# A decoder block on eight cores: the opening reordered (input part first, both heads per part, norm sum, third gate, banks)

## The edit

- The first input part (`x_raw`, k = 0) is loaded ahead of the first weights. The first piece of unit 0 is 512 columns instead of 1024, and the host lays unit 0 out by part, both heads side by side: the piece holds parts 0 and 1 of both heads.
- TensorE runs heads 0 and 1 alternately from part 0 on. VectorE makes `X_lo` of part 0 ahead of the low half of the first weights; ScalarE does the like, and begins with an activation of one column of `ones`.
- The matmul with ones for the norm's sum comes after two parts of head 2 instead of four.
- VectorE reads the third gate (`gate_out(2)`) ahead of the two decays instead of after them.
- The `i` tiles go to banks 2, 3, 4, 5 instead of 4, 5, 2, 3, their start waits for two gates read instead of three, and the third is waited for at the third tile. The own projections go to banks 3 and 2 instead of 5 and 4, and the waits of the `v` tiles on the gates' read-out move to tiles 2 and 3.

```diff
@@ -98,6 +98,7 @@
 C_IDENT, C_NEGM, C_MASK = 0, 128, 256
 C_ALL = C_MASK + (LEVELS + 1) * P
 X_PARTS = [(0, 1), (1, 2), (2, 4), (4, 6), (6, 8)]
+FIRST = D // 2
 X_PART_OF = (0, 1, 2, 2, 3, 3, 4, 4)
 
 SEMS = """
@@ -259,11 +260,12 @@
 
             sp.dma_start(vec[:], vecs).then_inc(sem["vec_in"], 16)
 
-            sp.dma_start(raw[0][:, 0:D], weights[0, :, 0:D]).then_inc(sem["first_in"], 16)
             for i, (k0, k1) in enumerate(X_PARTS):
                 sp.dma_start(x_raw[:, k0:k1], xT[:, k0:k1]).then_inc(x_in[i], 16)
+                if i == 0:
+                    sp.dma_start(raw[0][:, 0:FIRST], weights[0, :, 0:FIRST]).then_inc(sem["first_in"], 16)
                 if i == 1:
-                    sp.dma_start(raw[0][:, D:], weights[0, :, D:]).then_inc(raw_in[0], 16)
+                    sp.dma_start(raw[0][:, FIRST:], weights[0, :, FIRST:]).then_inc(raw_in[0], 16)
             load(1)
             for u in range(2, UNITS):
                 v = previous_user(RAW_SLOT, u)
@@ -322,7 +324,8 @@
                 for k in range(k0, k1):
                     if ready:
                         pe.wait_ge(sem[ready], k + 1)
-                    wh, wl = (w[s][:, (c * KT + k) * P:(c * KT + k + 1) * P] for w in (W_hi, W_lo))
+                    at_ = 2 * k + c if u == U_F else c * KT + k
+                    wh, wl = (w[s][:, at_ * P:(at_ + 1) * P] for w in (W_hi, W_lo))
                     for n, (w, a) in enumerate(((wh, hi), (wh, lo), (wl, hi))):
                         for bank, cols in dest:
                             mm = pe.matmul(bank, w, a[:, k, cols], start=(k == 0 and n == 0), stop=(k == KT - 1 and n == 2),
@@ -355,7 +358,7 @@
                 mm.then_inc(sem[name], 1)
 
             F_BANK = (0, 2, 4, 0)
-            TILE_BANK = (4, 5, 2, 3)
+            I_BANK, V_BANK = (2, 3, 4, 5), (4, 5, 2, 3)
             halves = lambda b: [(ps[:, b, :], slice(0, HALF)), (ps[:, b + 1, :], slice(HALF, T))]
 
 
@@ -368,23 +371,22 @@
 
             pe.wait_ge(sem["hi_first"], 1)
             pe.wait_ge(sem["lo_first"], 1)
-            first_forget(0, 0, 2)
-            begin(U_F)
-            first_forget(1, 0, 2)
-            for k in range(2, KT):
+            for k in range(KT):
+                if k == 2:
+                    begin(U_F)
                 for h in range(2):
                     mm = first_forget(h, k, k + 1)
                     if k == KT - 1:
                         tick(mm, f"f{h}")
 
             begin(U_F + 1)
-            forget(2, 0, 4)
+            forget(2, 0, 2)
             pe.wait_ge(sem["x_sq"], KT - 1)
             pe.wait_ge(sem["ones_made"], 1)
             for c in range(2):
                 mm = pe.matmul(ps[:, 6 + c, :], ones[:], SQ[:, c * HALF:(c + 1) * HALF], start=True, stop=True)
             mm.then_inc(sem["norm0_pe"], 1)
-            tick(forget(2, 4, KT), "f2")
+            tick(forget(2, 2, KT), "f2")
             pe.wait_ge(sem["r_ready"], 1)
             for t in range(8):
                 mm = pe.matmul(ps[:, 6, t:t + 1], SQ[:, t * P:(t + 1) * P], ones[:, 0:1], start=True, stop=True)
@@ -416,9 +418,11 @@
                             t = 4 * quad + i
                             if part == 0 and quad:
                                 pe.wait_ge(sem[f"{name}_left"], i + 1)
-                            elif name == "v" and t == 1:
-                                pe.wait_ge(sem["gate_left"], 4)
-                            mm = rows(u + part, window(X_hi, t), window(X_lo, t), 4 * part, ps[:, TILE_BANK[i], :],
+                            elif name == "v" and part == 0 and t >= 2:
+                                pe.wait_ge(sem["gate_left"], t + 1)
+                            elif name == "i" and part == 0 and t == 2:
+                                pe.wait_ge(sem["f_left"], 3)
+                            mm = rows(u + part, window(X_hi, t), window(X_lo, t), 4 * part, ps[:, (I_BANK if name == "i" else V_BANK)[i], :],
                                       part == 0, part == 1)
                             if part == 1:
                                 tick(mm, f"{name}{t}")
@@ -429,7 +433,7 @@
                                 step()
 
 
-            pe.wait_ge(sem["f_left"], 3)
+            pe.wait_ge(sem["f_left"], 2)
             token_tiles("i", U_I, {0: lambda: turn_keys(0), 1: lambda: turn_keys(1), 5: lambda: turn_keys(2), 7: lambda: turn_keys(3)})
 
 
@@ -443,7 +447,7 @@
                         pe.wait_ge(sem["q_left"], b - 1)
                     else:
                         pe.wait_ge(sem["gate_left"], b - 4)
-                tick(rows(u, window(X_hi, 0), window(X_lo, 0), 4 * (u % 2), ps[:, 5 - b % 2, :], u % 2 == 0, u % 2 == 1), f"u{u}")
+                tick(rows(u, window(X_hi, 0), window(X_lo, 0), 4 * (u % 2), ps[:, 3 - b % 2, :], u % 2 == 0, u % 2 == 1), f"u{u}")
 
             own_unit(4)
 
@@ -503,7 +507,6 @@
                 pe.wait_ge(sem["qb_ready"], 2)
                 turn(1, ytok, 4, "yaT_pe")
 
-            pe.wait_ge(sem["gate_left"], 3)
             pe.wait_ge(sem["i_left"], 8)
             pe.wait_ge(sem["qT_ready"], 1)
             token_tiles("v", U_V, {**{2 + lev: lambda lev=lev: level_scores(lev) for lev in range(LEVELS + 1)},
@@ -841,9 +844,17 @@
 
             dve.memset(ones[:], 1.0).then_inc(sem["ones_made"], 1)
 
+            def input_lo(k):
+
+                dve.wait_ge(sem["x_hi"], k + 1)
+                dve.scalar_tensor_tensor(X_lo[:, k], x_raw[:, k], vec[:, V_MIX + k:V_MIX + k + 1], X_hi[:, k].bitcast(F32),
+                                         ALU.mult, ALU.subtract).then_inc(sem["x_lo"], 1)
+
+            dve.wait_ge(sem["vec_in"], 16)
+            input_lo(0)
             dve.wait_ge(sem["hi_first"], 1)
-            dve.tensor_tensor(W_lo[0][:, 0:D], raw[0][:, 0:D], W_hi[0][:, 0:D].bitcast(F32), ALU.subtract).then_inc(sem["lo_first"], 1)
-            dve.wait_ge(sem["vec_in"], 16)
+            dve.tensor_tensor(W_lo[0][:, 0:FIRST], raw[0][:, 0:FIRST], W_hi[0][:, 0:FIRST].bitcast(F32), ALU.subtract)\
+               .then_inc(sem["lo_first"], 1)
             l0, l1 = vec[:, V_LB0:V_LB0 + 4], vec[:, V_LB1:V_LB1 + 4]
             link(dve.tensor_tensor(lb[:, 0], l0, l1, ALU.max))
             link(dve.tensor_tensor(lb[:, 1], l0, lb[:, 0], ALU.subtract))
@@ -856,13 +867,12 @@
                     dve.wait_ge(sem["x_sq"], n - 1)
                 dve.tensor_tensor(SQ[:], sq[0][:] if n == 1 else SQ[:], sq[n % 4][:], ALU.add).then_inc(sem["x_sq"], 1)
 
-            for k in range(KT):
-                dve.wait_ge(sem["x_hi"], k + 1)
-                dve.scalar_tensor_tensor(X_lo[:, k], x_raw[:, k], vec[:, V_MIX + k:V_MIX + k + 1], X_hi[:, k].bitcast(F32),
-                                         ALU.mult, ALU.subtract).then_inc(sem["x_lo"], 1)
+            for k in range(1, KT):
+                input_lo(k)
                 if k == 1:
                     hi_made(dve, 0)
-                    dve.tensor_tensor(W_lo[0][:, D:], raw[0][:, D:], W_hi[0][:, D:].bitcast(F32), ALU.subtract).then_inc(sem["lo_dve"], 1)
+                    dve.tensor_tensor(W_lo[0][:, FIRST:], raw[0][:, FIRST:], W_hi[0][:, FIRST:].bitcast(F32), ALU.subtract)\
+                       .then_inc(sem["lo_dve"], 1)
                 if k >= 4:
                     add_square(k - 3)
             split_hi(1)
@@ -913,11 +923,11 @@
             split_lo(2)
             gate_and_key(0)
             gate_and_key(1)
+            gate_out(2)
             decay(0)
             decay(1)
             decayed_key(0)
             decayed_key(1)
-            gate_out(2)
             gate_out(3)
             split_hi(3)
             split_lo(3)
@@ -939,18 +949,18 @@
             dve.tensor_copy(St[:], ps[:, 0, :]).then_inc(sem["S_left"], 1)
             split_lo(7)
             part_done(5)
-            dve.tensor_scalar(qbtok[:], ps[:, 5, :], r_own, 0.125, ALU.mult, ALU.mult).then_inc(sem["q_left"], 1)
+            dve.tensor_scalar(qbtok[:], ps[:, 3, :], r_own, 0.125, ALU.mult, ALU.mult).then_inc(sem["q_left"], 1)
             split_lo(8)
             split_lo(9)
             part_done(7)
 
             dve.wait_ge(sem["sig_q"], 1)
-            dve.scalar_tensor_tensor(qtok[:], ps[:, 4, :], r_own, sigq[:], ALU.mult, ALU.mult).then_inc(sem["q_left"], 1)
+            dve.scalar_tensor_tensor(qtok[:], ps[:, 2, :], r_own, sigq[:], ALU.mult, ALU.mult).then_inc(sem["q_left"], 1)
             split_lo(10)
             split_lo(11)
             part_done(9)
             dve.wait_ge(sem["sig_g"], 1)
-            dve.scalar_tensor_tensor(sg[:], ps[:, 5, :], r_own, sigg[:], ALU.mult, ALU.mult).then_inc(sem["q_left"], 1)
+            dve.scalar_tensor_tensor(sg[:], ps[:, 3, :], r_own, sigg[:], ALU.mult, ALU.mult).then_inc(sem["q_left"], 1)
             split_lo(12)
             dve.wait_ge(sem["qaT_pe"], 1)
             dve.tensor_copy(qT[:], ps[:, 7, :]).then_inc(sem["qT_ready"], 1)
@@ -1312,8 +1322,8 @@
                 act.wait_ge(sem["linear_done"], TICK[name])
 
```

(20 more changed lines are left out.)

## What the kernel has to compute

```python
def rms_norm(x, gain):
    return x * lax.rsqrt(jnp.mean(x * x, axis=-1, keepdims=True) + EPS) * gain

def hgrn2_mixer(q, f_pre, i, g, lb, norm_gain):      # 4 heads of 128
    f = lb + (1.0 - lb) * jax.nn.sigmoid(f_pre)
    k = 1.0 - f
    log_f = jnp.log(f)
    ...
    # along the tokens: S = decay * S + k * i ; o = q * S

def reference(x, mem, ...):
    h = rms_norm(x, g_mix)                           # x: 1024 tokens x 1024
    q_a, f_a, i_a, o_a, q_b, k_b, v_b = jnp.split(h @ w_in, IN_OFFSETS, axis=-1)   # 7 x 512 columns
    y_a = hgrn2_mixer(q_a, f_a, i_a, o_a, lb, g_hgrn)
    y_b = stick_breaking_mixer(q_b, k_b, v_b)
    gate_a, gate_b = jnp.split(jax.nn.sigmoid(h @ w_gate), 2, axis=-1)
    x = x + (gate_a * (y_a @ w_proj_a) + gate_b * (y_b @ w_proj_b)) @ w_out
    x = x + cross_attention(rms_norm(x, g_xattn), rms_norm(mem, g_mem), w_xq, w_xkv, w_xo)
    x = x + swiglu(rms_norm(x, g_ffn), w_ffn_in, w_ffn_out)
    return rms_norm(x, g_final)
```

## The kernel as it stood

| | |
|---|---|
| time, median of 3 runs | 534.22 us (533.63 to 534.48) |
| the profiled execution's own time | 535.14 us |
| span of its slowest core (core 4) | 533.4 us; the eight cores 521.8 to 533.4 |
| TensorE (PE) busy | 497.0 us, 93% |
| VectorE (DVE) busy | 342.9 us, 64% |
| ScalarE (ACT) busy | 283.3 us, 53% |
| DMA | 90.72 MB, mean 170 GB/s |
| chain that ended last | PE 76%, DVE 11%, ACT 6%, issue 5%, DMA 2% |

### One profiled run, no edit

The page is one execution under the profiler, slowest core; times in us unless marked ns, Lnnn a source line. Parts: engine busy times, 40 slices in busy tenths (PEclk is TensorE's granted clock), DMA queues, the critical chain, the costliest instruction groups (busy, mean ns, idle before and its releaser), DMA issues.

```text
span 533.4 us, 6029 instructions; the slowest of 8 cores (521.8 to 533.4 us)
## 1 busy us (share of the span) xinstructions
PE 497.0 (93%) x2368; PEld 416.9 (78%) x2368; DVE 342.9 (64%) x344; ACT 283.3 (53%) x318; POOL 0.2 (0%) x4
## 2 busy tenths in 40 slices
PE   0999899999999999999969969999999989999995
PEld 0787688888888888877968969877788768888884
DVE  1793974235876536567944593699763688778783
ACT  3845454344674213755431541686665796666753
POOL 0000000000000000000000000000000000000000
PEclk9999989999889999999997977888998978888999
DMA  7960420625953004020201397589974799999201
GB/s 203 336 221 0 159 79 1 237 80 165 308 194 122 0 1 154 6 79 0 80 15 65 106 316 288 176 257 315 329 249 174 230 323 347 339 348 346 117 1 40
DMA packets 13564, 90.72 MB, mean 170 GB/s; under 512 B 1632, under 2 KB 1888, under 8 KB 3040
## 3 DMA queue, kind: packets, MB, share of 16 engines
q1 hardware_dynamic: 12816, 88.63, 49.6%
q10 hardware_dynamic: 720, 1.70, 1.1%
HBM read 89.81 MB, written 0.52 MB: 169 GB/s over the span
## 4 chain that ended last, share of the span: by engine, by line
PE 76%; DVE 11%; ACT 6%; issue 5%; DMA 2%; SPq 0%; ACTq 0%; DVEq 0%
PE ps L341 45%; PE ps L328 13%; PE ps L786 6%; DVE W_lo L836 3%; PE ps L563 3%; DMA x_raw<-x_t 2%; ACT W_hi L1289 1%; DVE el L1075 1%; PE ps L455 1%; PE ps L484 1%; DVE Kb L839 1%; PE ps L552 1%; PE ps L354 1%; ACT Kb L1289 1%; PE ps L662 1%
## 5 line engine op out<-in xcount | busy, mean ns | idle before, releaser
L836 DVE TENSOR_TENSOR W_lo<-raw,W_hi 128x2048 fp32r<-128x2048 f32 x78 | 176.9, 2287 | 62.1 <-ACT W_hi L1289 60.9
L1289 ACT ACTIVATE W_hi<-raw 128x2048 fp32r<-128x2048 f32 (+1 forms) x77 | 144.7, 1892 | 81.0 <-PE ps L341 52.7
L341 PE MATMUL ps<-W_hi,X_hi 128*128 128x512 f32 x184 | 75.6, 411 | 2.4 <-DVE fx L881 2.4
L341 PE MATMUL ps<-W_hi,X_lo 128*128 128x512 f32 x184 | 74.1, 403 | 0.0
L341 PE MATMUL ps<-W_lo,X_hi 128*128 128x512 f32 x184 | 74.0, 402 | 0.0
L328 PE MATMUL ps<-X_hi,W_hi 128*128 128x512 f32 x128 | 42.7, 415 | 14.0 <-DVE X_lo L861 14.0
L341 PEld LDWEIGHTS ps<-W_hi,X_hi 128*128 128x128 f32 x184 | 36.0, 196 | 9.7 <-DVE fx L881 2.8
L341 PEld LDWEIGHTS ps<-W_hi,X_lo 128*128 128x128 f32 x184 | 36.1, 196 | 7.8
L341 PEld LDWEIGHTS ps<-W_lo,X_hi 128*128 128x128 f32 x184 | 36.0, 196 | 7.0
L328 PE MATMUL ps<-X_lo,W_hi 128*128 128x512 f32 x128 | 41.3, 405 | 0.0
L328 PE MATMUL ps<-X_hi,W_lo 128*128 128x512 f32 x128 | 40.8, 401 | 0.0
(11 more groups left out here) (228 smaller groups left out, 818.2 us busy)
## 6 DMA issues: line engine op xcount, KB each, us to landing
raw<-weights SPq DMA_DIRECT2D x79, 1024.0 KB, 9.8
x_raw<-x_t SPq DMA_DIRECT2D x3, 1024.0 KB, 13.8
raw<-weights SPq DMA_DIRECT2D x2, 512.0 KB, 9.0
x_raw<-x_t SPq DMA_DIRECT2D x2, 512.0 KB, 10.0
mask<-constants ACTq DMA_DIRECT2D x1, 512.0 KB, 4.1
X<-x_own ACTq DMA_DIRECT2D x1, 512.0 KB, 10.6
gfin<-g_final_rows ACTq DMA_DIRECT2D x1, 512.0 KB, 14.3
out_own<-X SPq DMA_DIRECT2D x2, 256.0 KB, 2.3
```

What stands on the lines that cost most here:

```text
L341: mm = pe.matmul(bank, a(kx + k), w, start=(first and k == 0 and n == 0), stop=(last and k == 3 and n == 2), skip_group_check=True)
L836: dve.tensor_tensor(W_lo[s][:], raw[RAW_SLOT[u]][:], W_hi[s][:].bitcast(F32), ALU.subtract).then_inc(sem["lo_dve"], 1)
L1289: return act.activation(dst, src, func, **kw)
```

## Forecast, written ahead of the run

The prediction took the opening to be bound first by data, then by TensorE. Gains of 2.4 (sooner start), 2.4 (wait) and 1.8 us (lower clock) sum to 6.6; less some 0.8 for new waits: 528.4 us, range 525.8 to 531.6.

## On the chip

Run time went down by 1.1%.

The kernel after takes 528.17 us (median of 4 runs, 527.51 to 528.95), the kernel before beside it 534.03 us (533.63 to 534.48): ratio 0.989, 95% interval 0.987 to 0.991.

The account below looks back on a forecast made before the run.

Parts of the forecast that it names:

- The sooner start: Opening: input loaded first, landing at about 7.9 us, puts the first matmul at 11 to 12.3 us; 2.4 us gained.
- The later input parts come no sooner: Opening loads: later parts keep their times, TensorE hardly starves; norm's sum can't start ahead of the last squares' addition at 38.85 us.
- The third gate at about 54 us, keys near 60, TensorE at the `i` tiles at about 61.5 us: Gate chain: VectorE's gate work moves up 5 us, so the third gate is read long before TensorE needs it.
- The wait of 2.4 us and 1.8 us at the lower clock go: TensorE at the `i` tiles: idle wait for the third gate and slow 12 matmuls behind it vanish; 2.4 + 1.8 us.
- Other banks by themselves cost nothing: Bank change of the tiles: claimed to cost nothing by itself; no term in the sum.
- The 0.8 us taken off for new small waits: Deduction from the 6.6 us sum: some 0.8 us lost to small new waits.
- The way to the other side: Opening: weights' piece lands late, gaps at the third part hold TensorE's clock low, later waits absorb the rest; about 536 us.

## Looking back

### Why the prediction was right, and in which steps it was not

The forecast was 528.4 us with a range of 525.8 to 531.6; 528.17 us was measured. The main cause of the gain is shown: TensorE is the bound in the opening, and two stretches in which it did nothing or ran slowly were taken out of it, one behind the other. Loading the input part first brought the first matmul from 13.4 to 10.5 us (mean of eight cores); the loading alone made cores of equal granted clock 3.1 us faster. The wait for the third gate, 2.4 us and some 1.9 us at a low clock behind it, went away. Three parts of the change act on it: the third gate read by VectorE ahead of the two decays, the `i` tiles in other banks so that they start after two gates are read, and the norm's sum two parts of a head sooner. Together, with the loading as before, they made cores of equal clock 3.8 us faster, 0.5 us short of the sum of the two terms, which is what the runs resolve. The whole change gave 6.5 us on cores of equal clock, and about 5.9 us of the slowest core. That the forecast came within 0.3 us is in part luck: the start gained more than its term, and the amount taken off was only in part for the right reason.

- **The sooner start, forecast as 2.4 us with the first matmul at 11 to 12.3 us.** Right in kind, too small as a mean: 2.9 us, with the first matmul at 9.3 to 11.7 us. The input part was forecast for 7.9 us and landed at 7.2 us on core 4 and 8.4 us on the slowest core. For the late cores 2.4 was the better figure (14.3 to 11.7 us). That the halved first weights would land in the same time or a little later held: on five of eight cores ScalarE waited another 0.35 to 1.51 us for them.
- **"The later input parts come no sooner", and the norm's sum not ahead of 38.85 us.** Wrong. The queue issued the third input part at 3.0 instead of 5.1 us, ScalarE began on it at 15.3 instead of 16.95 us on core 4, and the last addition of squares ended at 37.2 us. The norm's matmuls started at 37.4 us, not at 39. The error cost nothing, as TensorE needed the gates no sooner.
- **The third gate at about 54 us, keys near 60, TensorE at the `i` tiles at about 61.5 us.** On core 4: 52.9 us at its end, 59.8 us, and 60.2 us. The order that the step rested on held. The keys came out by two errors: by the step's own terms (65.2 us, less 5, plus the 1.15 of the third gate) the last of them would be ready at 61.3 us, but VectorE's work on the gates moved up by 6.5 us (from 48.1 to 41.6), not by 5.
- **The wait of 2.4 us and 1.8 us at the lower clock go.** Right. Before, 12 matmuls behind the wait took 4.61 us on core 4, where the granted clock was 0.79 as a mean of the 8 us from 64 us on, and after they take 2.73 us at a clock of 1.00. In the record of core 4 before, TensorE idles for 2.4 us up to 66.4, the clock is still 1.00 from 66 to 67 us, 0.50 (the level of 1.2 GHz) from 68 to 70, and 1.00 again from 71. The Trainium skill ("TensorE: Matmul & The Clock Gate", section "What's actually happening") says that idleness lowers the array's clock from 2.4 to 1.2 GHz; that agrees with this trace. Not every such wait does it: with the loading alone changed, two of eight cores had the same wait of 2.4 us and kept a clock of 1.00.
- **"Other banks by themselves cost nothing", and the wait laid to the norm's and the third gate's new places.** The cause was only half seen. Each of the three parts removes the whole wait by itself. With only the read-out moved, only the banks changed, or only the norm's sum sooner, TensorE took 99.1, 99.0 and 99.1 us from its first matmul to the state products (the first matmuls behind the opening that no wait holds up), where it took 103.4 to 103.8 before; with all three, 99.2. Two of the three are spare. The banks are no neutral detail: with them alone the `i` tiles started at 62.1 us on core 4, more than 1 us before VectorE began to read that gate.
- **The 0.8 us taken off for new small waits.** The amount came out, the reason only in part: behind the opening no new wait stands on TensorE. Within it, cores on which the first input part lands early wait for the third part, 0.3 to 0.9 us on three cores in the profile of the kernel after, and up to 1.7 us when the whole change was run again. These are not the slowest cores; in both profiles of the kernel after, the slowest core is the one that starts last (in the second, one core began at 8.6 us and had a span of 508.3 us, another began at 12.0 and had 511.9). No run isolates what took the 0.9 us between the mean gain of the opening, 6.8, and the slowest core's 5.9.
- **The way to the other side, a starved TensorE at about 536 us.** Its first half happened, on three of eight cores and with waits of 0.3 to 0.9 us. TensorE didn't make that time up (the core with 0.9 us took 100.5 us from first matmul to state products, the cores without such a wait and at a clock of 1.00 98.6 to 99.4), but it came out of the early start of these cores, and their clock stayed at 1.00 or rose to it by 38 us.

What stays open: whether the kernel before has no wait for the third gate on cores that run at 0.81 in this stretch of the opening. The spans say so (533.9 and 534.0 us before on the two cores concerned, 533.5 to 535.0 us with any one of the three parts), and so does the sum of VectorE's rows, but no trace shows it. The parts of the loading (input first, a smaller first piece of weights, both heads from the first part on) were not run apart, so it isn't known which of them the 3.1 us need.

### What to carry to other kernels

When a short wait stands between two engines, count how many parts of a change would each remove it: a tile started in a bank that is free, the producer's read-out moved ahead of work that nobody waits for yet, or the producer's own release sooner. They don't add, and the cheapest is enough. A gain in front of everything did add to one further on here, within what the runs resolve (3.1 and 3.8 us alone, 6.5 together), but moving the first transfer shifts a whole chain with it and leaves a wait between engines at its size. Judge the opening by the core whose data land last, not by the mean.

### What the runs showed of the hardware

- The same transfer lands at very different times on the eight cores of one execution: with the whole change, ScalarE began on the first input part at 5.3 us on core 0 and at 8.7 us on core 1. This spread is as large as the gain of reordering the loads. Of the 3.4 us between the two, 2.0 are left at the state products, and the spans are 508.3 and 511.9 us.
- A core can run at a granted clock of 0.81 from 24 to beyond 170 us while TensorE is never idle (core 6, with only the third gate's read-out moved): the 48 matmuls of the fourth gate took 12.73 us there and 11.05 us on the cores at 1.00. From 190 to 220 us it had 1.00, with TensorE still never idle. The Trainium skill ("TensorE: Matmul & The Clock Gate", section "Seeing it yourself") tells of a limiter that takes the clock to 13/16, or 81.2%, for a whole die and as long as the load lasts. The value agrees. That it takes a whole die does not agree with this case, nor that it lasts as long as the load, and the measurement decides: in that run, cores 6 and 7 had 0.81 while core 4 of the same die had 1.00 in the same stretches.
- On such cores a gain that consists of removing a wait for VectorE was not there (533.9 and 534.0 us before and 533.5 to 535.0 us after), while cores at a clock of 0.97 or more in the same runs gained 4 to 5 us. A comparison by the slowest core's time alone gave ratios of 1.002 with the read-out moved and 1.003 with the banks changed, and would have called these parts useless.
